# Deltanet encoder block on eight cores: the chunk inverse with 64x64 weights, and the embedding projection ahead of the output projections

**Trace summary.** How to read it: one execution, slowest core, us unless ns; L and a number is a source line. 1 busy time by engine, 2 the same in 40 slices (tenths; PEclk the granted TensorE clock), 3 DMA queues, 4 the chain that set the end, 5 groups by cost and what they waited for, 6 DMA issues and landing times.

```text
span 372.5 us, 8822 instructions; the slowest of 8 cores (358.1 to 372.5 us)
## 1 busy us (share of the span) xinstructions
PE 304.3 (82%) x3998; PEld 187.4 (50%) x3998; DVE 116.0 (31%) x256; ACT 104.8 (28%) x223; POOL 21.6 (6%) x28
## 2 busy tenths in 40 slices
PE   0679999767697656789699989998889999796853
PEld 0669896666696323244265655664334333221243
DVE  1773785675240500121314362222111000000114
ACT  4731489352226100113022211144131111000132
POOL 1540202000000100000004000000000000000000
PEclk9967999986898967859889999998999999989985
DMA  7996330300300699711553339999799999999700
GB/s 181 305 331 156 113 116 0 116 2 2 116 5 4 183 309 326 252 67 50 182 225 116 114 128 355 291 359 288 266 321 326 327 341 338 344 350 386 318 0 28
DMA packets 15572, 74.86 MB, mean 201 GB/s; under 512 B 3632, under 2 KB 6320, under 8 KB 7088
## 3 DMA queue, kind: packets, MB, share of 16 engines
q1 hardware_dynamic: 15536, 74.31, 60.0%
HBM read 74.04 MB, written 0.26 MB: 199 GB/s over the span
## 4 chain that ended last, share of the span: by engine, by line
PE 62%; DVE 13%; DMA 11%; issue 8%; ACT 4%; SPq 0%; DVEq 0%; ACTq 0%
PE dense L995 27%; DMA a_wide<-stream 8%; PE extra L784 7%; PE dense L712 3%; PE dense L714 3%; DMA xn<-x_in 2%; PE dense L713 2%; PE dense L1035 2%; PE extra L853 2%; DVE n_lo L1316 2%; PE extra L886 2%; PE dense L1011 2%; DVE kv_lo L528 2%; PE extra L896 2%; PE extra L826 1%
## 5 line engine op out<-in xcount | busy, mean ns | idle before, releaser
L712 PE MATMUL dense<-n_hi,kv_hi 128*128 128x264 f32 x128 | 43.9, 343 | 15.0 <-DVE kv_lo L528 12.6
L714 PE MATMUL dense<-n_hi,kv_lo 128*128 128x264 f32 x128 | 40.1, 314 | 1.5 <-issue 1.5
L713 PE MATMUL dense<-n_lo,kv_hi 128*128 128x264 f32 x128 | 40.1, 313 | 0.0
L712 PEld LDWEIGHTS dense<-n_hi,kv_hi 128*128 128x128 f32 x128 | 27.6, 216 | 17.9 <-DVE kv_lo L528 13.1
L784 PE MATMUL extra<-ring_c 32*32 32x32 f32 x1296 | 17.9, 206 | 15.9 <-issue 15.9
L714 PEld LDWEIGHTS dense<-n_hi,kv_lo 128*128 128x128 f32 x128 | 27.9, 218 | 1.8 <-issue 1.7
L784 PEld LDWEIGHTS extra<-ring_c 32*32 32x32 f32 x1296 | 16.0, 117 | 23.9 <-issue 23.4
L713 PEld LDWEIGHTS dense<-n_lo,kv_hi 128*128 128x128 f32 x128 | 27.9, 218 | 0.0
L995 PE MATMUL dense<-ring_b,n_own 128*64 128x512 f32 x72 | 27.8, 649 | 0.0
L1217 ACT ACTIVATE conv_t<-dense 128x512 f32<-128x512 f32 x12 | 7.2, 598 | 72.3 <-PE dense L995 63.8
L995 PE MATMUL dense<-ring_b,k_t 128*64 128x512 f32 x88 | 26.0, 596 | 1.0 <-issue 1.0
(11 more groups left out here) (301 smaller groups left out, 464.8 us busy)
## 6 DMA issues: line engine op xcount, KB each, us to landing
ring_b<-stream SPq DMA_DIRECT2D x29, 1024.0 KB, 14.2
ring_a<-stream SPq DMA_DIRECT2D x28, 1024.0 KB, 11.7
ring_c<-stream SPq DMA_DIRECT2D x6, 1024.0 KB, 9.6
a_wide<-stream SPq DMA_DIRECT2D x3, 1024.0 KB, 16.8
xn<-x_in SPq DMA_DIRECT2D x4, 528.0 KB, 9.5
ring_a<-stream SPq DMA_DIRECT2D x2, 512.0 KB, 9.8
masks<-masks_in SPq DMA_DIRECT2D x1, 800.0 KB, 12.7
h_t<-x_own SPq DMA_DIRECT2D x1, 256.0 KB, 12.7
```

The costliest lines, as they stand in the source:

```text
L712: mm(o, kv_hi[:, i % 2, w], n_hi[:, k, t], start=first_k, stop=False)
L713: mm(o, kv_hi[:, i % 2, w], n_lo[:, k, t], start=False, stop=False)
L714: last = mm(o, kv_lo[:, i % 2, w], n_hi[:, k, t], start=False, stop=last_k)
```

**Timings so far.**

| | us |
|---|---|
| median of three runs (369.03 to 372.56) | 370.35 |
| the profiled execution, its own time | 374.3 |
| its span, core 0, the slowest | 372.5 |
| spans of the other cores | 358.1 to 367.3 |
| TensorE busy on core 0 | 304.3 (82%) |
| VectorE, ScalarE, GpSimd busy | 116.0, 104.8, 21.6 |
| DMA moved | 74.86 MB |

**Reference program.**

```python
# gated_delta_rule, per head and chunk of 64 tokens
decay = jnp.exp(jnp.where(tri, g[..., :, None] - g[..., None, :], -jnp.inf))
a = jnp.where(strict, jnp.einsum('bhncd,bhnjd->bhncj', kb, k) * decay, 0.0)
t_inv = lax.linalg.triangular_solve(eye + a, jnp.broadcast_to(eye, a.shape),
                                    left_side=True, lower=True, unit_diagonal=True)
u = t_inv @ vb
w = t_inv @ (kb * jnp.exp(g)[..., None])
...
# encoder block
merged = (jax.nn.sigmoid(gate_a) * (y_a @ w_a_out[i])
          + jax.nn.sigmoid(gate_dn) * (y_dn @ w_dn_out[i]))
h = h + merged @ w_o[i]
n2 = rms_norm(h, g_ffn[i])
h = h + jnp.square(jax.nn.relu(n2 @ w_ff1[i])) @ w_ff2[i]
gate_p = jax.nn.sigmoid(rms_norm(h, g_ple[i]) @ w_ple_gate[i])
h = h + gate_p * (p[i] @ w_ple_proj[i])
```

**Patch.** The inverse works with 64x64 weights: n, tri_x (a diagonal form of xt) and g_wide are kept 64 columns wide with zeros outside their blocks, and a matmul takes a chunk (64 partitions) instead of a quarter; the moving operand stays compact, 32 columns. cross2 keeps its 32x32 blocks. n has two buffers instead of six. The wide copies are made in the loop: g_wide by VectorE behind each grow, tri_x by ScalarE in each join. Direction masks are applied once to a (decay on VectorE), not in each level. The compact masks, their twelve DMAs and GpSimd's work on them go; GpSimd makes ident32 alone. Level 1 is made ahead of the fill, first_inverse, key_lengths and scan_columns come later, tokens(3) ahead of kk, decayed_keys behind the last join. In JOBS pp stands ahead of wd, so pp's two units are the last of the scan's fill.

```diff
@@ -71,7 +71,7 @@
-for _w, _n in (("wa", 2), ("ga", 2), ("gd", 2), ("wd", 2), ("pp", 2), ("wo", 2), ("f1", D_FF // PW), ("f2", 2), ("pg", 2)):
+for _w, _n in (("wa", 2), ("ga", 2), ("gd", 2), ("pp", 2), ("wd", 2), ("wo", 2), ("f1", D_FF // PW), ("f2", 2), ("pg", 2)):
...
@@ -220,21 +220,19 @@
-    s += [("kk", 0), ("kk", 1)]
     upto(("tokens", H - 1))
-    s += [("key_factors",), ("make_k", 0), ("make_k", 1), ("seed",)]
+    s += [("kk", 0), ("kk", 1), ("key_factors",), ("make_k", 0), ("make_k", 1), ("seed",), ("level", 1)]
     fill(START_FILL)
     for l in range(GROW):
         for what in ("grow", "join") if l else ("grow",):
             for g in range(GROUPS):
                 s.append((what, g, l))
                 fill(INVERSE_FILL)
-                if l == 0 and g == 0:
-                    s += [("key_lengths",), ("scan_columns",)]
-            if what == "grow":
+            if what == "grow" and l:
                 s.append(("level", l + 1))
-        if l == 2:
-            s.append(("decayed_keys",))
+            if what == "grow" and l < 2:
+                s += [("scan_columns",)] if l else [("first_inverse",), ("key_lengths",)]
+    s.append(("decayed_keys",))
@@ -256,9 +254,9 @@
-    s += [*job_units(wd), ("evac", wd), *job_units(pp), ("turn", wd), ("finish", wd), ("evac", pp)]
-    s += [*job_units(wo)[:4], ("turn", pp), ("finish", pp), *job_units(wo)[4:], ("evac", wo), ("turn", wo), ("finish", wo)]
+    s += [*job_units(wd), ("evac", wd), ("turn", wd), ("finish", wd)]
+    s += [*job_units(wo), ("evac", wo), ("turn", wo), ("finish", wo)]
...
         def level_masked(eng, l):
...
+            return eng.tensor_tensor(n_wide[l % 2], a_sets, off[l].unsqueeze(1).broadcast_to([P, SH, C]), ALU.mult)
...
@@ -657,13 +642,6 @@
-            for t in range(4):
-                rows, h = quarter(t), t % 2
-                for x in range(2):
-                    sp.dma_start(dirs_c[rows, :, quarter(x)], from_dirs[rows, :, quarter(x ^ h)]).then_inc(maskin_s, 16)
-                sp.dma_start(off_c[rows], from_off[rows, :, quarter(h)]).then_inc(maskin_s, 16)
...
-            def blocks(g, at, lhs, rhs, out_of=0, rhs_of=0):
-
-                for i in range(g * GS, (g + 1) * GS):
-                    for t in range(4) if i < NB * H else (2, 3):
-                        last = mm(compact_bank(at)[quarter(t ^ out_of), i - g * GS, :], lhs(i, quarter(t)),
-                                  rhs(i, quarter(t)), start=True, stop=True)
+            def chunks(g, at, lhs, rhs):
+
+                for i in range(GS):
+                    for e in range(2) if g * GS + i < NB * H else (1,):
+                        last = mm(compact_bank(at)[half(e), i, :], lhs(half(e), i), rhs(half(e), i), start=True, stop=True)
                 return last
...
             def join(g, l):
                 pe.wait_ge(gev_s[g], l)
                 if l == 1:
-                    pe.wait_ge(seed_s, 2)
+                    pe.wait_ge(seed_s, 3)
                     pe.wait_ge(kcopy_s, H)
                 else:
                     pe.wait_ge(xt_s[g], l - 1)
-                blocks(g, g, each(xt_c), each(g_c)).then_inc(join_s[g], 1)
+                chunks(g, g, sets_of(tri_x, g), sets_of(g_c, g)).then_inc(join_s[g], 1)
+                pe.wait_ge(gwide_s[g], l)
                 if g == 1:
                     pe.wait_ge(xt_s[0], l)
                 elif l > 1:
                     pe.wait_ge(xt_s[1], l - 1)
-                blocks(g, 2, each(g_c), each(xt_c)).then_inc(join_s[g], 1)
+                chunks(g, 2, lambda rows, i: g_wide[g][rows, i, :], sets_of(xt_c, g)).then_inc(join_s[g], 1)
...
@@ -1134,29 +1112,22 @@
             def join(g, l):
                 act.wait_ge(join_s[g], 2 * l - 1)
                 A(of_group(x_c, g), compact_bank(g), ACT.Copy).then_inc(x_s[g], 1)
                 act.wait_ge(join_s[g], 2 * l)
+                for h in range(2):
+                    A(of_group(tri_x, g)[:, :, quarter(h)], compact_bank(2), ACT.Copy, scale=in_half[h])
                 A(of_group(xt_c, g), compact_bank(2), ACT.Copy).then_inc(xt_s[g], 1)
...
+            def decay(g):
+
+                dve.wait_ge(dexp_s, g + 1)
+                if g == 0:
+                    link(V.tensor_tensor(a_own, a_t[:, 0, 0], inc64[1].unsqueeze(1).broadcast_to([P, H, C]), ALU.mult))
+                link(V.tensor_tensor(a_t[:, g], a_t[:, g], dirs[:, g * GB:(g + 1) * GB].unsqueeze(2)
+                                     .broadcast_to([P, GB, H, C]), ALU.mult))
...
+            def first_inverse():
+
                 dve.wait_ge(seed_s, 1)
-                V.tensor_tensor(xt_c, n_c[0], ident32[:].unsqueeze(1).broadcast_to([P, SH, Q]), ALU.add).then_inc(seed_s, 1)
+                V.tensor_tensor(tri_x, n_wide[0], fold.unsqueeze(1).broadcast_to([P, SH, C]), ALU.add).then_inc(seed_s, 1)
+                dve.wait_ge(seed_s, 2)
+                V.tensor_tensor(xt_c, tri_x[:, :, quarter(0)], tri_x[:, :, quarter(1)], ALU.add).then_inc(seed_s, 1)
...
             def grow(g, l):
                 dve.wait_ge(gap_s[g], l + 1)
...
+                if l:
+                    dve.wait_ge(gev_s[g], l)
+                    for h in range(2):
+                        last = V.tensor_scalar(g_wide[g][:, :, quarter(h)], of_group(g_c, g), in_half[h], None, ALU.mult)
+                    last.then_inc(gwide_s[g], 1)
...
-            def compact_masks():
-
-                pool.wait_ge(maskin_s, 16 * 12)
+            def make_ident32():
+
                 pool.wait_ge(masks_in_s, 16)
...
```

**Estimate beforehand.** Bound: the weight stream behind the links, delayed by TensorE's inverse. Core 0: 372.5 - 18.5 (stretch) - 3.7 (its start) - 1.5 (projection) = 348.8 us; core 4 351.1, +2 for the slowest 353, profiled run 355; range 346 to 369.

**Effect.** The kernel now needs 6.2% less time.

The changed kernel takes 348.46 us (median of 4 runs, 346.62 to 351.52) against 370.67 us for the kernel before: a ratio of 0.938, 95% interval 0.931 to 0.946. The ratio leaves out the run of 351.52 us, in which the cores of one die ran over 1% longer at a lower clock. The forecast was 355 us. The profiled run took 347.36 us, with a longest span of 345.5 us, on core 1 now.

The account below looks back on a forecast made before the run.

Parts of the forecast that it names:

- Rival F: Weight stream: the scan starts earlier, but the stream of eight cores does not end earlier; 369 us, chance 0.05.
- The price of a wide pass: Inverse: a 64x64 pass costs 2.46 us for 1.62, so 13 passes give TensorE 10.9 us more work.
- C: Rival, inverse: wide pairs as cheap as narrow ones; stretch 66 us, time 339 us, chance 0.06.
- B: Rival, inverse: weight loads do not overlap; 3.46 us a pass, stretch 89 us, time 361 us, chance 0.13.
- The rest of the work: Stretch from grow(0, 1) to first maps, core 0: about 60 us of work at 2.4 GHz, becoming 71 us.
- (a): Stretch on core 0 before the change: waits "issue" in front of inverse and dense matmuls, 20.6 us in all.
- The issue waits: Stretch: TensorE running dry of instruction packets; 6.9 us of work a packet, so 5 of 20.6 us kept.
- D: Rival, stretch: issue waits are not instruction supply and stay, the clock with them; 380 us, chance 0.07.
- The clock: Stretch: it falls where TensorE has been idle; 7 of 20.3 us lost at 1.2 GHz kept.
- The start of the stretch: Ahead of grow(0, 1): level 1 made ahead, so it starts at 82.7 instead of 86.42 us, -3.7 us.
- The projection's move: Around o_turn: the projection's slab frees a ring_b slot sooner and fills the DMA stretch at 262 to 265 us, -1.5 us.
- E: Rival, inverse: copies on VectorE and ScalarE become the path; 355 + 17 = 372 us, chance 0.07.

Follow-up runs that it names:

- same-half run: Changed kernel with a pass's loops exchanged, all blocks of one array half and then the other: 395.21 us profiled (395.21 to 405.57 over four) against 369.57.
- own-sets run: Changed kernel with the four own sets of group 1 issued as two 32x32 quarters each, other blocks 64x64: 347.51 us, ratio 0.941.
- the quarters: Changed kernel with every 64x64 block of the inverse issued again as two 32x32 quarters, all else kept: 362.39 us against 369.57, ratio 0.983.
- the double passes: Changed kernel with each of the 13 passes of 64x64 blocks issued twice, 936 matmuls more: 399.89 us in one run.

**Why the prediction was right, point by point.**

The mechanism held and the gain came out larger: 348.46 us lie inside 346 to 369, 6.5 us below the 355 forecast. That it came so near is in part luck: terms that were too high and terms that were too low offset each other. By its steps:

- **The scan's start sets the end.** Right. Scan to end was 152.3 to 156.4 us before and 152.4 to 156.7 after, and in the kernels that were slowed down to 390 us (same half) it is 151.2 to 153.4; over all runs it lay between 149.6 and 160.4. The prediction wanted the start near 198 us; it came at 187.4 to 193.1. Rival F falls. That the weight stream is the reason, as the prediction says, no run tests by itself.
- **The price of a wide pass.** 2.46 us forecast, 2.45 measured. C would have needed 0.8 us, B 3.46 us; the same-half run shows that a price like B's (52 ns a pair) is real for loads that do not alternate, and that alternating ones overlap. 13 x (2.45 - 1.62) = 10.8 us of work more, as forecast. The Trainium skill (TensorE: Matmul & The Clock Gate, LDWEIGHTS) has P / 1.2 ns, 53 ns for 64 columns: loads for one half (52 ns) agree, the alternating order (30.6 ns) does not.
- **The rest of the work, mis-sized.** I had about 60 us of work in the stretch before, and so 71 after; measured are 74.4. By the trace of core 0 before, 36.2 of its 80.1 busy us lay at 1.2 GHz, so the work was 80.1 - 18.1 = 62.0 us. I had charged the whole 40.6 us of low clock with its half, though TensorE also spent part of them waiting, which (a) had counted already. From 62.0 to 74.4 are 12.4 us, of which the passes explain 10.8; where the other 1.6 us come from is open.
- **The issue waits, mis-sized.** 5 us kept, none left. I set 6.9 us of work against 6.99 us of supply and let some remain; it was 7.2, and the quiet half had room to spare. That it was this close the own-sets run shows: 8% more matmuls and the waits return. D falls with the quarters (17.1 us of waits come back on core 0 with the small blocks alone) and the double passes. The Trainium skill (Runtime: NRT & Kernel Launch, Instruction fetch mechanics) calls the crossing of a block mostly hidden; with 7.2 us of work to each that is what the trace shows, with 62.0 / 17.6 = 3.5 us it is not.
- **The clock, mis-sized.** 7 us kept, none left in the stretch. I scaled the loss with the waits. It does not scale: with the copies doubled a single wait of 2.9 us went with 3.4 us at 1.2 GHz on some cores and 20.5 us on others, one of 1.25 us in the changed kernel with none, and the same-half run has 0.8 us of waits in the stretch and 37 to 67 us at 1.2 GHz.
- **The start of the stretch.** -3.7 us forecast for core 0, -6.1 measured, part of it luck. The order of the steps is worth 2 to 4 us by the run that undoes it; on cores 2, 3 and 5, which have no early stretch at the low clock in either profile, grow(0, 1) comes 1.1 to 3.2 us earlier. The rest on core 0 fits that it had 10.2 us at 1.2 GHz ahead of grow(0, 0) in the one profile and 1.2 us in the other.
- **The projection's move.** -1.5 us forecast, none seen, though the DMA share at that place rose from 0.62 to 0.91. The step took a filled hole for an earlier end.
- **The copies.** Costed at nothing, and right: 384 ns for g_wide's and 525 ns for tri_x's in the profile after, with no wait of a join for them. E falls.
- **Slowest of eight, +2 us.** It was core 1, 5.5 us over core 0, and not by waits in the stretch: it entered the stretch 5.6 us later. Cores 4 and 5 end within 0.4 us of it by another way, the 156.7 us from scan to end. Cores 0 and 1 from 24 to 36 us (columns of the earlier trace rows):

```profile
24.00:36.00 12.00, 11.80 (x145) 11.09 (x143) 6.96 (x19) 4.19 (x7) 0.00 (x0) 1.00 0.82 289
...
24.00:36.00 12.00, 12.00 (x76) 11.77 (x77) 3.56 (x13) 0.59 (x3) 0.00 (x0) 0.57 0.80 279
```

Core 1 has 0.57 there and does half the matmuls. It comes behind four waits of 0.8 us for n_lo that core 0 has too and one of 1.3 us for kv_lo, which cores 3, 4 and 5 have too without the low clock. In the kernel before cores 0, 4, 6 and 7 had such an early stretch. Which cores get it differs from profile to profile, and why is open.

The terms err partly against each other: work +3.4, a wait for v_tok +1.2, issue waits -5, clock -7, start -2.4, projection +1.5. That is -8.3 us from the 348.8 us forecast for core 0, 340.5 against 340.0 measured. With the work and the wait for v_tok right and the rest as forecast, the prediction would have said 360 us. Of the rivals' sums C gives 338 us and not 339, and the 369 us of F have no working; neither bears on the forecast.

**What to carry to other kernels.**

Where many tiny matmuls follow one another, count them per packet of instructions and set the work that one packet holds against the time between packets, in the stage where the weights flow and not in the quiet one; fewer, dearer matmuls can be faster, even when TensorE gets more work. Order neighbouring blocks so that their weight loads alternate between the halves of the array. Price a wait by the clock behind it as well as by its length, with a wide range, and do not count a filled hole in the stream as time won before the end is seen to move.

**What was not expected of the hardware.**

- The granted clock went to 1.2 GHz while TensorE never stopped: with 64-column loads for one half in a row it fell from 1.00 to 0.50 and stayed there for 13.4 us of work without a gap.
- One and the same wait of 2.9 us went with 3.4, 10.2 or 20.5 us at the low level, depending on the core, so with 2 to 10 us of lost work.
- 32x32 blocks cost 10 to 12.5 ns each among themselves but 23 ns behind 64x64 blocks (the own sets in quarters).
- The end of the kernel depends little on TensorE's clock in the tail. Core 5 of the kernel before and of the changed one, the same 80 us counted from the start of the scan to within 1 us:

```profile
266.00:346.00 80.00, 68.62 (x329) 24.95 (x325) 5.15 (x13) 6.78 (x12) 0.00 (x0) 0.98 0.91 311
...
250.00:330.00 80.00, 78.26 (x342) 27.96 (x339) 5.15 (x13) 6.77 (x12) 0.00 (x0) 0.81 0.91 310
```

The clock is 0.98 and 0.81, the DMA share the same, and core 5 needs 156.4 and 156.7 us from scan to end. On core 7 it is 155.3 and 155.2 us with the clock as low; cores 4 and 6, where it fell too, lost 3.1 and 2.0 us. The 0.81 is no mix of the two levels: on cores 4 to 7 the trace has it without a break for some 90 us.
